# Numbering the expert slots round groups of four partitions, alike in both halves

### Which function is being tuned?

```python
h = silu(einsum('nd,edf->nef', xt, w1)) * einsum('nd,edf->nef', xt, w3) * gates[..., None]
out = einsum('nef,efd->nd', h, w2)      # 32 experts, D = 1024, D_EXPERT = 256
```

### Which lines change?

Slots now run in both halves alike. Within each 32 partitions, slot 0 to 7 go to the first partition of the eight groups of four, slot 8 to 15 to the second partition in reverse order of the groups, and so on; slots 32 to 63 do the same in the next 32 partitions. `hot_slot` is computed for one half only and its product runs twice, once for each half of the result's partitions. `hT_rev` is gone.

```diff
-        hT_rev = sg
-        hot_slot = at("hot_slot", MOE + 8, [P, 2 * NC, 2 * CAP], BF16)
+        hot_slot = at("hot_slot", MOE + 8, [P, 2 * NC, CAP], BF16)
...
-            tie(pool.iota(slot_no[:, 0:CAP], [[1, CAP]], base=0, channel_multiplier=0, allow_small_or_imprecise_dtypes=True))
-            tie(pool.iota(slot_no[:, CAP:2 * CAP], [[-1, CAP]], base=CAP - 1, channel_multiplier=0, allow_small_or_imprecise_dtypes=True))
+            places = slot_no[:].rearrange("p (h c a b) -> p h c a b", h=2, c=2, a=8)
+            for half in range(2):
+                for b in range(4):
+                    odd = b % 2
+                    tie(pool.iota(places[:, half, :, :, b], [[CAP // 2, 2], [-1 if odd else 1, 8]], base=8 * b + 7 * odd,
+                                  channel_multiplier=0, allow_small_or_imprecise_dtypes=True))
...
                     for c in range(NC):
-                        last = pe.matmul(bank[2][:, 0:4 * NE], hot_slot[:, NC * i + c, :], row_of[:, i, c, :],
-                                         start=False, stop=i == 1 and c == NC - 1)
+                        for half in range(2):
+                            last = pe.matmul(bank[2][64 * half:64 * half + 64, 0:4 * NE], hot_slot[:, NC * i + c, :], row_of[:, i, c, :],
+                                             start=False, stop=i == 1 and c == NC - 1)
...
                         for n in range(2):
-                            rows = hT[ab] if n == ab else hT_rev[ab]
-                            last = pe.matmul(bank[6 + ab][64 * n:64 * n + 64, :], rows[:, 64 * f:64 * f + 64],
+                            last = pe.matmul(bank[6 + ab][64 * n:64 * n + 64, :], hT[ab][:, 64 * f:64 * f + 64],
                                              w2s[s][:, f, n * 512:(n + 1) * 512], start=f == 0, stop=f == 1)
...
-                full = [P, NC, 2 * CAP]
+                full = [P, NC, CAP]
                 return dve.tensor_tensor(hot_slot[:, NC * i:NC * i + NC, :], bc(rank[:, NC * i:NC * i + NC].unsqueeze(2), full),
-                                         bc(slot_no[:].unsqueeze(1), full), ALU.is_equal)
+                                         bc(slot_no[:, 0:CAP].unsqueeze(1), full), ALU.is_equal)
...
                 def hidden_rows(ab):
-                    h = bank[5][:, ab * P:(ab + 1) * P]
-                    dve.tensor_copy(hT[ab][:], h)
-                    return dve.tensor_copy(hT_rev[ab][:].rearrange("p (f s) -> p f s", f=2), h.rearrange("p (f s) -> p f s", f=2)[:, :, ::-1])
+                    return dve.tensor_copy(hT[ab][:], bank[5][:, ab * P:(ab + 1) * P])
```

### What does the profiler show before the change?

How to read it: one execution, slowest core, us unless ns; L and a number is a source line. 1 busy time by engine, 2 the same in 40 slices (tenths; PEclk the granted TensorE clock), 3 DMA queues, 4 the chain that set the end, 5 groups by cost and what they waited for, 6 DMA issues and landing times.

```text
span 1155.4 us, 20558 instructions
## 1 busy us (share of the span) xinstructions
PE 1032.5 (89%) x8711; PEld 800.2 (69%) x8711; DVE 423.3 (37%) x969; ACT 311.4 (27%) x723; POOL 192.5 (17%) x191
## 2 busy tenths in 40 slices
PE   6999999999999899778877699999998999778785
PEld 6999988965898665444443499999997655444442
DVE  5242465247327311111103856545347221101016
ACT  6245344247214112111112521221232212111110
POOL 7344213130000222122110000000001222121110
PEclk9999999979899999899889889999999999888898
DMA  7423122420636999999996723243677999999975
GB/s 225 96 92 98 39 67 69 113 94 2 228 154 270 352 414 416 417 417 417 416 415 244 182 56 101 65 110 117 213 151 300 414 417 416 417 418 416 416 317 215
DMA packets 115013, 282.83 MB, mean 245 GB/s; under 512 B 23102, under 2 KB 70250, under 8 KB 98504
## 3 DMA queue, kind: packets, MB, share of 16 engines
q1 hardware_dynamic: 105192, 263.64, 61.3%
q0 software_dynamic: 9728, 17.85, 4.1%
HBM read 270.55 MB, written 27.02 MB: 258 GB/s over the span
## 4 chain that ended last, share of the span: by engine, by line
PE 65%; DMA 24%; DVE 6%; ACT 2%; SPq 1%; issue 1%; POOL 1%; DVEq 0%; POOLq 0%; ACTq 0%
DMA w<-in_w_dram 22%; PE banks L995 12%; PE banks L1091 12%; PE banks L934 10%; PE banks L702 10%; PE banks L701 6%; PE banks L1007 4%; DVE H L1897 2%; PE banks L673 1%; SPq L408 1%; PE banks L895 1%; PE banks L879 1%; PE banks L862 1%; DVE H L1904 1%; DMA xr<-x_rows,gidx 1%
## 5 line engine op out<-in xcount | busy, mean ns | idle before, releaser
L995 PE MATMUL banks<-w,xgT 128*64 128x256 f32 x2048 | 256.1, 409 | 67.1 <-DMA w<-in_w_dram 65.9
L995 PEld LDWEIGHTS banks<-w,xgT 128*64 128x64 f32 x2048 | 163.1, 148 | 168.8 <-DMA w<-in_w_dram 67.7
L1819 DVE TENSOR_TENSOR hh<-banks,sg 128x128 f32<-128x128 f32 x64 | 18.6, 291 | 399.1 <-ACT sg L1358 399.1
L606 POOL DMA_INDIRECT y_rows<-ys,yidx x60 | 59.6, 994 | 354.5 <-ACT ys L1373 354.5
L1007 PE MATMUL banks<-w,hT 128*64 128x512 f32 x256 | 116.9, 598 | 0.3
L1007 PE MATMUL banks<-w,sg 128*64 128x512 f32 x256 | 116.4, 599 | 0.0
L1091 PE MATMUL banks<-xc_hi,wc_hi 128*128 128x272 f32 x384 | 110.5, 290 | 0.3 <-DVE xc_lo L1440 0.3
L1091 PE MATMUL banks<-xc_lo,wc_hi 128*128 128x272 f32 x384 | 110.4, 290 | 0.0
L1091 PE MATMUL banks<-xc_hi,wc_lo 128*128 128x272 f32 x384 | 109.2, 294 | 0.9 <-DVE wc_lo L1910 0.9
L602 POOL DMA_INDIRECT xr<-x_rows,gidx x32 | 33.6, 1049 | 404.8 <-DVE yidx L1794 394.5
L592 POOL TENSOR_TENSOR wab_lo<-wab,wab_hi 128x512 fp32r<-128x512 f32 x56 | 77.1, 1407 | 128.2 <-ACT wab_hi L1167 127.5
(11 more groups left out here) (305 smaller groups left out, 1931.3 us busy)
## 6 DMA issues: line engine op xcount, KB each, us to landing
w<-in_w_dram SPq DMA_DIRECT2D x192, 1024.0 KB, 22.4
wab<-in_w_in_ab_dram SPq DMA_DIRECT2D x13, 1024.0 KB, 5.3
wc<-in_w_in_c_dram SPq DMA_DIRECT2D x24, 512.0 KB, 5.6
yab<-y_rows SPq DMA_DIRECT2D x16, 512.0 KB, 6.8
wo<-in_w_out_ab_dram SPq DMA_DIRECT2D x4, 1024.0 KB, 6.2
x_rows<-XF SPq DMA_DIRECT2D x8, 512.0 KB, 3.2
wo<-in_w_out_c_dram SPq DMA_DIRECT2D x4, 1024.0 KB, 5.9
H<-in_x_prompt_dram SPq DMA_DIRECT2D x4, 512.0 KB, 8.4
```

Of the source, the lines that this page charges most:

```text
L606: pool.indirect_dma_start(y_dram[l][:, :], bass.IndirectOffsetOnAxis(ap=index.bitcast(U32), axis=0), ys[i][:, :], None, bounds_check=4 * T ...
L995: last = pe.matmul(bank[hb][64 * f:64 * f + 64, 0:2 * P].rearrange("p (w j) -> p w j", w=2), xgT[i][:, k, 64 * ab:64 * ab + 64], w13[s][:, ...
L1819: dve.tensor_tensor(hh[ab][:], bank[3 + ab][:, P:2 * P], sg[ab][:], ALU.mult).then_inc(hh_ok, 1)
```

### How fast was the old version?

| what | value |
|---|---|
| the profiled execution's time, median of three runs | 1158.41 us |
| span of the profiled execution | 1155.4 us |
| TensorE busy | 1032.5 us (89%) |
| VectorE busy | 423.3 us (37%) |
| ScalarE busy | 311.4 us (27%) |
| GpSimd busy | 192.5 us (17%) |
| moved by DMA | 282.83 MB |
| share of the chain that ended last: TensorE | 65% |
| share of the chain that ended last: DMA | 24%, of it 22% the weights `w` |

### Faster or slower?

Faster: a run takes 0.93% less time than it did.

The kernel takes 1146.88 us after the change (median of four runs, 1145.98 to 1148.21) against 1158.68 us before (median of four, 1158.37 to 1160.27): a ratio of 0.9907, with a 95% interval of 0.989 to 0.9924. The profiled execution took 1148.21 us, its span is 1146.5 us; it is the slowest of the four, so the two profiles differ by 8.9 us where the medians differ by 11.8 us.

What follows compares the result with a forecast made beforehand. The prediction took the weights' transfers, at about 417 GB/s, to set the pace in both mixtures. Terms of -8 - 1.4 - 0.8 + 0.7, about -9.5 to -10 us, gave 1148.5 us, range 1140 to 1156.

Steps and rivals of the forecast that it cites:

- The tail: At the end of each mixture's weights, evened loads land 5 to 6 us sooner; TensorE follows, 8 us in all.
- three small terms: Beside the tail's gain: routing -1.4 us, the last pair -0.8 us, the iotas +0.7 us.
- Routing: Before each mixture, in serial routing, two slot comparisons taking 1.56 us halve: 0.7 us less per layer.
- The last pair: One reversed copy of 0.28 us leaves each layer's last pair of experts twice, about 0.4 us.
- The iotas: Six more iotas near 0.25 us delay the constants by 1.5 us, of which perhaps 0.7 us is felt.
- The way to slower: New order crowds rows onto half the DMA engines, which work about 47 us longer, 1205 us; slower: 0.06.

### Why was the prediction right?

**The main cause.** The order of the slots is the whole gain, as far as can be measured: put alone into the kernel before, it took 1145.17 us against 1156.19 us (ratio 0.9903), and the changed kernel with its slots counted upwards again took 1155.89 us (0.9998). A mixture's weights are spread over 16 DMA engines, and so are the rows that GpSimd gathers and scatters, about 10% of the engines' packet time there. An expert fills 34 of 64 slots on average. With slots counted from one end of each half, the filled ones lay on some engines more than on others; those fell behind during some 220 us at full rate, and the ring of six experts hid it until no load was left to issue. Then the lag showed as a tail of about 14 us in which the rate sank and TensorE waited. The new order deals the slots out in turn, and the rate now falls from its level to nothing within 3 to 7 us. No trace shows the engines one by one, so the lag of some of them is inferred. What says that the place of a row among the 128 partitions chooses its engine is a variant with slots 0 to 31 crowded onto half of the groups of four partitions: it took 1173.21 us, and the end of its weights ran at half of the rate, 209 of 417 GB/s. An engine for every eight neighbouring partitions is out: counted upwards, slots 0 to 31 would then crowd half of the engines too, and that variant took 1155.89 us.

The Trainium skill (DMA: Bandwidth & Descriptors, "The descriptor swizzle") states for a transfer of 128 partitions that an engine serves four neighbouring partitions and four more 32 further on, engines 0 to 7 in the lower half and 8 to 15 in the upper. The half rate with the rows crowded agrees with it, though the Trainium skill speaks there of a plain transfer and these are indirect. An estimate by that layout of the Trainium skill, with the reference's own count of frames per expert: in the first mixture the fullest engine moved 836 KB of rows before, 594 KB after and 1016 KB crowded, where the mean is 540 KB.

**The tail (predicted: loads land 5 to 6 us sooner, TensorE follows by 4.5 us in each mixture, 8 us of gain in all).** The mechanism was right and the size too small. From the start of routing to the last expert's first product the profiles show 5.67 us less in the first mixture and 4.73 us less in the second, 10.4 us; with the order alone put into the kernel before, 8.28 and 4.04 us, 12.3 us. I had held the gain to the single wait ahead of the last expert, and that wait is not where it lies: it fell from 4.53 to 1.73 us and from 4.75 to 4.33 us, 3.2 us in all. All waits of the hidden products for weights went from 65.9 to 59.8 us (before, then after; us, times, longest us):

```profile
PE banks L995 <- DMA w<-in_w_dram: 65.9, 28, 5.2
```

```profile
PE banks L999 <- DMA w<-in_w_dram: 59.8, 26, 4.6
```

Their sum isn't the gain either: in the changed kernel with slots counted upwards it was 71.2 us, and its time was that of the kernel before. This fits an end that is set by when the loads land, with TensorE's waits filling what its own work leaves free.

**Why the total came close.** The forecast was about 10 us less and 11.8 us were measured. The three small terms below (routing, the last pair, the iotas) were counted at -1.5 us together. Without the new order they were worth nothing measurable (1155.89 against 1156.19 us). That the tail gained more than forecast made up for it: this part of the agreement is luck.

**Routing (predicted: 0.7 us less in each layer, because it is serial).** This step failed. The table of slots did get 0.67 us shorter, but the transposes of the first gathered rows start 18.66 and 18.50 us after routing begins, where they started 18.42 and 18.41 us after it before. The timeline of the kernel before, then that of the kernel after (issue of the first gather, and the first use of its rows):

```profile
379.30 1.21 POOL L602 DMA_INDIRECT xr<-x_rows,gidx  x1 [121.27 <-DVE yidx L1794]
...
384.38 1.09 PE L989 MATMUL banks<-ident,xr 128*128 128x128 f32 x8 [1.73 <-DMA xr<-x_rows,gidx]
```

```profile
381.25 1.21 POOL L605 DMA_INDIRECT xr<-x_rows,gidx  x1 [120.71 <-DVE yidx L1797]
...
387.18 1.09 PE L993 MATMUL banks<-ident,xr 128*128 128x128 f32 x8 [2.44 <-DMA xr<-x_rows,gidx]
```

From issue to use it is 5.08 us before and 5.93 us after: what VectorE saved, the wait for the gather took back. In the profiles of all five kernels (before, after and three variants) and in both layers the use comes 18.4 to 18.7 us after routing begins, with the wide table or the half-wide one, so something other than the table sets it. Six loads of weights are issued within some 4 us around its beginning, and the gather may be waiting behind them; that was not tried.

**The last pair (predicted: one copy of 0.28 us less, twice in a layer, 0.4 us).** In either layer, from the transpose of the last pair's first expert to its output products it is 1.49 us before and 1.29 us after: 0.2 us each.

**The iotas (predicted: constants 1.5 us later, 0.7 us of it felt).** An iota is GpSimd's instruction that writes counted numbers, here the slot numbers. Eight take 1.77 us, two 0.44 us, and the first split of weights on GpSimd starts at 12.45 us instead of 11.58 us. The timeline of the kernel after shows TensorE waiting for it, which it doesn't in the three kernels with two iotas (the one before, and the two variants with slots counted upwards and with the rows crowded):

```profile
19.46 1.21 PE L705 MATMUL banks<-wab_lo,xc_hi 128*128 128x256 f32 x8 [1.28 <-POOL wab_lo L595]
```

These products start 0.89 us later than before. Routing begins 2.56 us later in that profile, though. The rest fits the granted clock of TensorE, which fell from the higher of its two levels (2.4 GHz) to the lower (1.2 GHz) in some of the five profiles and not in others, in two stretches ahead of routing. TensorE is about equally busy there in all five, 18.6 to 19.0 us in the first stretch and 17.6 us in the second. The windows from 180 to 200 us of the kernel before, then of the kernel after (busy us of TensorE first, granted clock third from the end):

```profile
180.00:200.00 20.00, 17.60 (x162) 16.21 (x161) 9.50 (x23) 9.34 (x54) 5.60 (x5) 1.00 0.28 86
```

```profile
180.00:200.00 20.00, 17.60 (x150) 16.21 (x149) 8.97 (x21) 8.93 (x52) 6.68 (x6) 0.91 0.28 87
```

| kernel | iotas | clock, 120 to 140 us | clock, 180 to 200 us | routing begins, us |
|---|---|---|---|---|
| after, rows crowded | 2 | 1.00 | 1.00 | 364.71 |
| before | 2 | 0.91 | 1.00 | 365.96 |
| after, slots counted upwards | 2 | 1.00 | 0.91 | 366.46 |
| before, new order alone | 8 | 1.00 | 0.91 | 367.24 |
| after | 8 | 0.91 | 0.91 | 368.52 |

A stretch of 20 us at 0.91 lacks 1.8 us of full clock. The kernel after has one such stretch more than the kernel before, and with the 0.89 us of the iotas that makes 2.7 us, where 2.56 us were measured. Why the clock fell in one profile and not in another the traces don't show; with one profile of each kernel it can be scatter between executions.

**The way to slower (predicted: rows crowded on half of the engines, about 47 us more).** The new order doesn't crowd them. In the variant that does, crowding cost 28.0 us beside the even order (1173.21 against 1145.17 us) and not 47. Two reasons are argued and not measured one by one: the partitions on the other half still take every slot from 32 up, and what TensorE waits for is only that part of the lag that is left when the last loads are due.

### What carries over to other kernels?

Where a transfer that moves only some of its rows runs beside a stream that fills all DMA engines, count the live rows on every engine, not only the bytes: an uneven tenth of the engines' packet time in the mixtures cost 1% of this kernel. Look at the end of the stream in slices of 1 us: here a rate that sank slowly after the last issue went with rows counted from one end, and a plateau at half of the full rate with rows on half of the groups. While the rate is full, a small imbalance can't be seen: it was 416 to 417 GB/s in the middle of the mixtures with the even order and with the old one. And take the gain from when the stream ends, not from one wait or from the sum of the waits.

### What did the runs show of the hardware?

An iota took 0.16 us when it wrote 16 numbers in each partition and 0.19 us when it wrote 64, with the gap to the next 0.22 us on average either way (0.44 us for two, 1.77 us for eight), so dealing out a constant in more pieces costs by the piece. And an indirect transfer whose unused rows are out of bounds keeps its partitions' engines: the rest of the rows is not dealt out anew, or the kernel with its rows crowded onto half of the groups would not have had its plateau at 209 GB/s.
